# Forgetting attention in fp32r halves, with the next head's projection between its turns

### Which function is being tuned?

```python
def forgetting_attention(q, k, v, lf):
    ...
    cT = jnp.cumsum(lf, axis=1).transpose(0, 2, 1)
    ...
        s = jnp.einsum('bqhd,bkhd->bhqk', qi, k, preferred_element_type=jnp.float32) * scale
        s = s + (ci[..., :, None] - cT[..., None, :])
        s = jnp.where(qpos[:, None] >= kpos[None, :], s, -jnp.inf)
        p = jax.nn.softmax(s, axis=-1)
        return jnp.einsum('bhqk,bkhd->bqhd', p.astype(v.dtype), v)
...
        fq = fx_q.reshape(B, S, FX_HEADS, FX_DH)
        fk = fx_k.reshape(B, S, FX_HEADS, FX_DH)
        fv = fx_v.reshape(B, S, FX_HEADS, FX_DH)
        flf = jax.nn.log_sigmoid(fx_f.astype(jnp.float32) + fx_b_f[l].astype(jnp.float32))
        fx_out = forgetting_attention(fq, fk, fv, flf).reshape(B, S, FX_W)
        x = x + jnp.concatenate([ml_out, fx_out], axis=-1) @ w_out[l]
        ...
        u = jax.nn.relu(rmsnorm(x, ln2[l]) @ w_ff1[l])
        x = x + (u * u) @ w_ff2[l]
```

### Which lines change?

The pairs are unrolled into 8 heads of four steps; a step has two blocks of 128 queries (j, order 3, 0, 2, 1). q and k are split into high and low fp32r parts. One score tile is two fp32r matmuls: rows [q high | q low] against [k high | k high], then [q high | ones, c] against [k low | minus c, ones] (68 rows). The copies onto other partitions are DMAs. The probabilities are turned as before; ACT copies the turned block as the high part and DVE subtracts to get the low part. The weights of the product with V are [V high | V low] (128 columns), the moving data 256 queries of turned high and then low. DVE adds the two output halves; the division by the sum of the probabilities is done at the end by POOL, with the inverses spread over partitions by way of DRAM. The next head's q and k unit is issued 12 matmuls a step between turns, into bank 7. The memory operand is parked in DRAM during the stage. In the FFN the second sweep waits per pair of banks, not for all of them.

```diff
-    ("fx_heads", 4, (1024, 1024)),
+    ("fx_heads", 1, (1024,) * 8),
...
+FX_J = (3, 0, 2, 1)
...
+            def fx_scores(h, s):
...
+                for ab in range(2):
...
+                    for c in range(0, 256 * (j + 1), HB):
+                        w = min(HB, 256 * (j + 1) - c)
+                        out = ps[:, bank + c // HB, at_:at_ + w]
+                        nc.tensor.matmul(out, fx_qa[:, e, qs], fx_ka[:, e, c:c + w], start=True, stop=False)
+                        last = nc.tensor.matmul(out, fx_qb[0:68, e, qs], fx_kb[0:68, e, c:c + w], start=False, stop=True)
...
+            def fx_turn(h, s, cs):
...
+                if 0 in cs:
+                    pe.wait_ge(fx["p"], 2 * k + 2)
...
+                        pe.wait_ge(fx["pl"], g - 1)
...
+            def fx_values(h, s):
...
+                    last = nc.tensor.matmul(out, fx_vs[:, e, kb, :], t[:, at_, cols], start=(x == 0), stop=(x == len(order) - 1))
...
+            for h in range(HEADS):
+                for s in range(4):
+                    j, m = FX_J[s], 2 * h + 3 + s // 2
+                    f0 = 12 * (s % 2)
+                    fx_turn(h, s, range(0, min(2, j + 1)))
+                    if s < 3:
+                        fx_scores(h, s + 1)
+                    elif h + 1 < HEADS:
+                        fx_scores(h + 1, 0)
+                    if j >= 2:
+                        fx_turn(h, s, (2,))
+                    if s or h:
+                        fx_values(*((h, s - 1) if s else (h - 1, 3)))
+                    if m < 2 * HEADS:
+                        fx_half(m, 7, f0, f0 + 6)
+                    if j >= 3:
+                        fx_turn(h, s, (3,))
+                    if m < 2 * HEADS:
+                        fx_half(m, 7, f0 + 6, f0 + 12)
...
+            for h in range(HEADS):
+                for s in range(4):
+                    j = FX_J[s]
+                    following = (h, s + 1) if s < 3 else (h + 1, 0)
+                    fx_turned_low(h, s, range(0, min(2, j + 1)))
+                    m = 2 * h + 2 + s // 2
+                    if s in (0, 2) and 3 <= m < 2 * HEADS:
+                        fx_low_parts(m)
+                    if following[0] < HEADS:
+                        fx_maximum(*following, 0)
+                    if j >= 2:
+                        fx_turned_low(h, s, (2,))
+                    if following[0] < HEADS:
+                        fx_maximum(*following, 1)
+                    if s or h:
+                        fx_take(*((h, s - 1) if s else (h - 1, 3)))
+                    if j >= 3:
+                        fx_turned_low(h, s, (3,))
...
+            act.wait_ge(sw["fx_v"], ST)
+            act.wait_ge(mem_moved, 32)
+            fx_value_high(0)
...
-                               free=lambda o: pe.wait_ge(ff["relu"], i * 8 + 8))
+                               free=lambda o: pe.wait_ge(ff["relu"], i * 8 + (5 + o // 2)))
```

More of the change, by code:

```diff
@@ L375, in load, with fx_loads, copies, inverse @@
                              if not isinstance(n, int) else units_d[n, :, 0:width]).then_inc(w_landed[slot], 16)
+            def fx_loads():
+                n0 = FIRST["fx_heads"]
+                def copies(m):
+                    u, hb = m // 2, m % 2
+                    e, cols = u % 2, slice(hb * HB, hb * HB + HB)
+                    landed = fx["dup0"] if e == 0 else fx["dup1"]
+                    sp.wait_ge(fx["q_hi"], 2 * m + 1)
+                    sp.dma_start(fx_qb[0:64, e, cols].bitcast(F32), fx_qa[0:64, e, cols].bitcast(F32)).then_inc(landed, 16)
+                    sp.wait_ge(fx["q_hi"], 2 * m + 2)
+                    sp.dma_start(fx_ka[0:64, e, cols].bitcast(F32), fx_ka[64:128, e, cols].bitcast(F32)).then_inc(landed, 16)
+                    if hb == 0:
+                        sp.dma_start(fx_qb[66:68, e, :].bitcast(F32), c_d[u]).then_inc(landed, 16)
+                        sp.dma_start(fx_kb[64:66, e, :].bitcast(F32), nc_d[u]).then_inc(landed, 16)
+                def inverse(h):
+                    rows = slice(64 * (h % 2), 64 * (h % 2) + 64)
+                    sp.wait_ge(fx["inv"], h + 1)
+                    sp.dma_start(inv_d[h % 2].rearrange("q p -> p q"), stat[:, 16 + 8 * (h % 2):24 + 8 * (h % 2)],
+                                 allow_slow_non_contiguous=True).then_inc(fx["inv_out"], 16)
+                    sp.wait_ge(fx["inv_out"], 16 * (h + 1))
+                    if h >= 2:
+                        sp.wait_ge(fx["out"], h - 1)
+                    sp.dma_start(fx_inv[rows, :], inv_d[h % 2].rearrange("q p -> (q p)").rearrange("(a c) -> a c", a=1)
+                                 .to_broadcast([64, S])).then_inc(fx["inv_in"], 16)
+                for n in range(n0, n0 + 3):
+                    sp.wait_ge(w_lo_ready, n - 1)
+                    load(n, n % 2, 1024)
+                sp.wait_ge(fx["ones"], 1)
+                for m in range(2):
+                    copies(m)
+                sp.wait_ge(s_norm["lo"], NORM_END["lnmem"])
+                sp.dma_start(memh_d, mem_hi[:, :, :].bitcast(F32)).then_inc(mem_moved, 16)
+                sp.dma_start(meml_d, mem_lo[:, :, :].bitcast(F32)).then_inc(mem_moved, 16)
+                copies(2)
+                for h in range(HEADS):
+                    n = n0 + 3 + h
+                    sp.wait_ge(w_lo_ready, n - 1)
+                    load(n, n % 2, 1024)
+                    for m in (2 * h + 3, 2 * h + 4):
+                        if m < 2 * HEADS:
+                            copies(m)
+                    inverse(h)
+                sp.wait_ge(fx["o"], 4 * HEADS)
+                sp.wait_ge(mem_moved, 32)
+                sp.dma_start(mem_hi[:, :, :].bitcast(F32), memh_d).then_inc(mem_moved, 16)
+                sp.dma_start(mem_lo[:, :, :].bitcast(F32), meml_d).then_inc(mem_moved, 16)
@@ L377, in _ @@
             for name, iterations, widths in SEGMENTS:
                 n0 = FIRST[name]
-                if iterations == 1:
+                if name == "fx_heads":
+                    fx_loads()
+                elif name == "w_out":
+                    for n in range(n0 + 3, n0 + 8):
+                        sp.wait_ge(w_lo_ready, n - 1)
+                        load(n, n % 2, 1024)
+                elif iterations == 1:
                     for u, width in enumerate(widths):
@@ L435, in _, with value_low, normalised @@
             b = FIRST["w_xo"] + 4
-            lows(a + 5, b)
+            n0 = FIRST["fx_heads"]
+            def value_low(h):
+                i, c, e = h // 2, 64 * (h % 2), h % 2
+                pool.wait_ge(fx["vh"], h + 1)
+                nc.gpsimd.tensor_tensor(fx_vs[:, e, :, 64 - c:128 - c], fx_vraw[:, i, :, c:c + 64],
+                                        fx_vs[:, e, :, c:c + 64].bitcast(F32), ALU.subtract).then_inc(fx["vl"], 1)
+            def normalised(h):
+                rows = slice(64 * (h % 2), 64 * (h % 2) + 64)
+                pool.wait_ge(fx["inv_in"], 16 * (h + 1))
+                pool.wait_ge(fx["o"], 4 * h + 4)
+                pool.wait_ge(w_lo_ready, min(n0 + h + 4, n0 + 10))
+                pool.wait_ge(fx["vl"], min(h + 2, 8))
+                nc.gpsimd.tensor_tensor(mix[rows, 4 + h // 2, :], fx_o[rows, :], fx_inv[rows, :], ALU.mult).then_inc(fx["out"], 1)
+                pool.wait_ge(fx["out"], h + 1)
+            lows(a + 5, n0 + 2)
+            value_low(0)
+            value_low(1)
+            low(n0 + 2, n0 % 2)
+            for h in range(HEADS):
+                if h >= 1:
+                    normalised(h - 1)
+                if h <= 6:
+                    low(n0 + h + 3, (n0 + h + 3) % 2)
+                if 1 <= h <= 6:
+                    value_low(h + 1)
+            normalised(7)
+            lows(n0 + 10, b)
             low_held(b, wxo_hi, wxo_lo)
@@ L972, in _, with fx_half @@
-            pe.wait_ge(s_fx["res"], 5)
-            sweep("w_out", "mix", A_hi, A_lo, META, sw["w_out"])
+            n0 = FIRST["fx_heads"]
+            def fx_half(m, bank, lo, hi):
+                u, hb = m // 2, m % 2
+                if lo == 0:
+                    pe.wait_ge(w_lo_ready, n0 + u + 1)
+                    if m >= 3:
+                        pe.wait_ge(fx["q_lo"], 2 * m)
+                cols = slice(META + hb * HB, META + hb * HB + HB)
+                for x in range(lo, hi):
+                    k, q = x // 3, x % 3
+                    w, v = ((w_hi, A_hi), (w_hi, A_lo), (w_lo, A_hi))[q]
+                    last = nc.tensor.matmul(ps[:, bank, :], w[:, (n0 + u) % 2, k * P:(k + 1) * P], v[:, k, cols],
+                                            start=(x == 0), stop=(x == 23))
+                if hi == 24:
+                    last.then_inc(*((fx["half"], 1) if hb == 0 else (unit_done, 1)))
@@ new lines, in fx_turn @@
+            def fx_turn(h, s, cs):
+                k, j = 4 * h + s, FX_J[s]
+                if 0 in cs:
+                    pe.wait_ge(fx["p"], 2 * k + 2)
+                for c in cs:
```

(169 more changed lines are left out.)

109 lines of the change are left out of this document (76 added, 33 removed).

### What does the profiler show before the change?

The page is one execution under the profiler, slowest core; times in us unless marked ns, Lnnn a source line. Parts: engine busy times, 40 slices in busy tenths (PEclk is TensorE's granted clock), DMA queues, the critical chain, the costliest instruction groups (busy, mean ns, idle before and its releaser), DMA issues.

```text
span 2913.1 us, 35547 instructions
## 1 busy us (share of the span) xinstructions
PE 2814.3 (97%) x13860; PEld 2297.5 (79%) x13860; DVE 979.7 (34%) x1258; ACT 920.7 (32%) x1464; POOL 555.1 (19%) x230
## 2 busy tenths in 40 slices
PE   7999999999999999899999999999999999999999
PEld 6777788898888887777687777877687888888887
DVE  3444423654222233735433333232323213122123
ACT  4355531112122124434434444343423112121122
POOL 1000011211222222311110000341012222222221
PEclk9899999999999999999999999999999999999999
DMA  3000001111111113211110002230011111111112
GB/s 121 13 13 13 14 22 51 51 44 37 46 52 44 47 55 118 94 59 37 44 42 18 22 15 79 67 107 29 22 51 44 51 44 51 50 45 51 44 51 87
DMA packets 37747, 141.74 MB, mean 49 GB/s; under 512 B 4052, under 2 KB 4308, under 8 KB 37384
## 3 DMA queue, kind: packets, MB, share of 16 engines
q1 hardware_dynamic: 32688, 115.36, 11.9%
q10 hardware_dynamic: 4952, 24.82, 2.2%
HBM read 131.69 MB, written 8.47 MB: 48 GB/s over the span
## 4 chain that ended last, share of the span: by engine, by line
PE 68%; issue 25%; POOL 3%; DVE 2%; ACT 1%; ACTq 0%; DMA 0%; POOLq 0%; DVEq 0%; SPq 0%
PE ps L454 41%; PE ps L535 13%; PE ps L657 3%; PE ps L554 3%; POOL w_lo L402 3%; PE ps L628 2%; PE ps L646 1%; PE ps L1016 1%; PE ps L513 1%; PE ps L1041 1%; PE ps L477 1%; PE ps L699 0%; PE ps L1057 0%; PE ps L643 0%; DVE stat L2244 0%
## 5 line engine op out<-in xcount | busy, mean ns | idle before, releaser
L402 POOL TENSOR_TENSOR w_lo<-w_raw,w_hi 128x1024 fp32r<-128x1024 f32 x213 | 523.9, 2460 | 2256.0 <-ACT w_hi L1116 2256.0
L454 PE MATMUL ps<-A_hi,w_hi 128*128 128x512 f32 (+2 forms) x2048 | 588.9, 373 | 6.5 <-DVE mla_tmp L1886 1.5
L454 PE MATMUL ps<-A_hi,w_lo 128*128 128x512 f32 (+2 forms) x2048 | 584.1, 371 | 1.5 <-issue 1.5
L454 PE MATMUL ps<-A_lo,w_hi 128*128 128x512 f32 (+2 forms) x2048 | 584.3, 371 | 0.0
L454 PEld LDWEIGHTS ps<-A_hi,w_hi 128*128 128x128 f32 x2048 | 365.7, 189 | 75.3 <-issue 7.2
L454 PEld LDWEIGHTS ps<-A_hi,w_lo 128*128 128x128 f32 x2048 | 367.2, 188 | 68.3 <-issue 1.7
L454 PEld LDWEIGHTS ps<-A_lo,w_hi 128*128 128x128 f32 x2048 | 367.2, 188 | 66.5
L1116 ACT ACTIVATE w_hi<-w_raw 128x1024 fp32r<-128x1024 f32 x213 | 224.6, 1055 | 579.6 <-PE ps L535 405.8
L2200 DVE TENSOR_TENSOR X<-ps,X 128x512 f32<-128x512 f32 x96 | 66.4, 692 | 409.6 <-PE ps L535 355.8
L535 PE MATMUL ps<-w_hi,U_hi 128*128 128x512 f32 x448 | 174.7, 390 | 4.6 <-ACT relu L1710 4.6
L535 PE MATMUL ps<-w_hi,U_lo 128*128 128x512 f32 x448 | 174.3, 389 | 0.0
(11 more groups left out here) (404 smaller groups left out, 3755.6 us busy)
## 6 DMA issues: line engine op xcount, KB each, us to landing
w_raw<-in_units SPq DMA_DIRECT2D x203, 512.0 KB, 3.4
X<-in_x ACTq DMA_DIRECT2D x4, 1024.0 KB, 11.5
X<-in_x ACTq DMA_DIRECT2D x1, 4096.0 KB, 15.0
x_spill<-X ACTq DMA_DIRECT2D x1, 4096.0 KB, 12.2
X<-x_spill ACTq DMA_DIRECT2D x1, 4096.0 KB, 12.2
out<-lnf_xn SPq DMA_DIRECT2D x8, 512.0 KB, 2.6
w_raw<-in_units SPq DMA_DIRECT2D x12, 256.0 KB, 2.6
negm_bc<-negm_rows ACTq DMA_DIRECT2D x4, 512.0 KB, 3.4
```

Of the source, the lines that this page charges most:

```text
L402: nc.gpsimd.tensor_tensor(w_lo[:, slot, :], w_raw[:, slot, :], w_hi[:, slot, :].bitcast(F32), ALU.subtract).then_inc(w_lo_ready, 1)
L454: last = nc.tensor.matmul(out, w[:, slot, o:o + m], v[:, k, cols] if k is not None else v[:, cols], start=(first and j == 0 and q == 0), s ...
```

### How fast was the old version?

| | |
|---|---|
| median of 3 runs | 2912.93 us (2910.96 to 2917.79) |
| the profiled execution: its own time | 2915.07 us |
| its span in the trace | 2913.1 us |
| PE busy | 2814.3 us (97%) |
| PEld busy | 2297.5 us (79%) |
| DVE, ACT, POOL busy | 979.7, 920.7, 555.1 us |
| granted TensorE clock, mean | 0.989 |
| forgetting attention in the trace | about 1525 to 1785 us |

### What was expected?

TensorE was taken to bound the stage, with DVE nearly as full after. Heads 208 us, projections 15 and bubble about 12 make 235 for 262; with w_out gap 4 and FFN 3, about 34 less: 2879, predicted 2877 us, range 2845 to 2900.

### Faster or slower?

Change in run time: -0.17%.

| | before | after |
|---|---|---|
| median, 20 runs each | 2913.86 us (2908.68 to 2920.37) | 2908.27 us (2903.93 to 2914.01) |
| ratio after / before | | 0.9983, 95% interval 0.9977 to 0.9990 |
| span in the trace | 2913.1 us | 2906.4 us |

The kernel is 5.6 us faster, a sixth of the forecast gain. To place the gain, one execution of each is cut at the same work: the end of the fx_v sweep, the first w_out matmul, the last product of the FFN's second sweep with U_hi.

A forecast was written before the change was run, and what follows sets the result against it.

The forecast's parts named there:

- the forecast gain: Whole kernel: about 34 us together, from the attention stage, the gap before w_out and the FFN waits.
- TensorE's work would fall to 24 us a head: Attention heads: TensorE's work falls to some 24 us a head, 190 us in all, not expected to be reached.
- DVE's work: Attention heads: maxima, masks, low parts and outputs, some 21 us a head, making DVE nearly as full as TensorE.
- 26 us a head, 208 us for eight: Attention heads: time expected with stalls included, on TensorE work of some 24 us a head.
- 2 to 3 us a head: Attention heads: stalls from low parts before the next maximum, and maxima and exponentials before the next turn.
- the 15 us ahead of the heads: Start of the attention stage: 15 us of projections standing ahead of the eight heads.
- 12 us of bubble: Ahead of the heads: memory operand leaves for DRAM and first probabilities have nothing beside them, about 12 us.
- The 262 us that I started from: Attention stage before the change, from 1524.5 to the first w_out matmuls near 1787 us, about 262 us.
- the gap of 4 us: End of the attention stage: a gap of about 4 us before w_out is lost.
- the 31 us of gain forecast for the stage: Attention stage: 235 us for 262, 27 less, and a gap of about 4 us before w_out lost.
- The FFN was sized too small, 3 us: FFN: its waits give back up to 4.6 us, taken as 3.
- The other side that I named: Attention steps: serial chain through low part, 8.5 us times 32, kernel about 2943 us; chance of slower 0.05.

### Why was the prediction wrong?

The main cause of the measured outcome: the attention rebuild took 5.5 us of TensorE's busy time out of a head, but put DVE and ACT into a loop with it that TensorE now waits for, and added an idle lead-in, so its stage went from 264.7 to 268.6 us; the 5.6 us of gain are no more than the changed wait in the FFN gives, which alone, in the kernel before, made it 8.7 us faster (2915.41 to 2906.68 us).

The matmul work was estimated well, in the main. I took it that TensorE's work would fall to 24 us a head. In the trace the matmuls start 0.2275 us apart for 512 columns, about 0.12 for 256, and a turn (transposes of probabilities) of eight takes 0.85 us, which gives 10.9 us of projections, 4.7 of scores, 3.8 of turns and 4.7 of values, 24.2 us. PE was however busy 25.9 us a head. Of this 1.7 us most goes with the short waits: a matmul ahead of a wait counts 0.39 us as busy where the next would have started after 0.23, and the one behind it starts about 0.1 us late, as measured at the waits of the FFN; for 22 listed waits in four heads that is an estimated 1.4 us a head. It was not in the sum. DVE's work was sized well, 21 us for 20.3 us measured.

The step that failed was the size of the stalls, "26 us a head, 208 us for eight". The mechanism was named rightly, low parts of q and k ahead of the next maximum, and maximum and exponential ahead of the next turn. But I set 2 to 3 us a head for it, where the trace lists 3.7 us of waits and 1.7 us more of busy time than the matmuls' own pace gives. Measured, a head takes 29.7 us and the eight together 234.1 us, 26 us more than forecast. The forecast was also too high at one place, and that hid a part of the miss: its 24 us for each of eight heads hold the projections of all eight, and the 15 us ahead of the heads count three of these 16 half units, 16.4 us at the measured pace, a second time. Three runs show what the loop is made of. With 1.9 us of DVE work a head taken from the low parts of q and k, a head fell by 1.7 us; with 3.7 us taken from the maxima, by 1.1 us; with 2.4 us of matmuls taken from TensorE, by 1.0 us. No engine is full (DVE 20.3, ACT 15.0, PE 25.9 of 29.7 us); each has a part of the time in which the others wait. With both cuts of DVE's work at once a head still took 29.5 us, as TensorE then waited 6.9 us in four heads for the DMA that copies k, and at a granted clock of 0.94 in a part of them.

The last head shows it without any change. It has no projection matmuls, 10.9 us less for TensorE than a full head, and still takes 26.5 us from its first turn to w_out, with waits and a lower clock in place of the work. In PE's timeline of the kernel after, at the end of the head before it, where the projections have already run out:

```profile
1753.93 1.76 PE L1101 MATMUL ps<-consts,fx_p 128*128 128x128 f32 x7 [5.37 <-ACT fx_p L1792]
1755.34 0.78 PE L1085 MATMUL ps<-fx_ka,fx_qa 128*128 128x512 f32 x1
1755.91 0.63 PE L1086 MATMUL ps<-fx_kb,fx_qb 68*128 68x512 f32 x1
1756.34 0.63 PE L1085 MATMUL ps<-fx_ka,fx_qa 128*128 128x512 f32 x1
...
1758.74 0.34 PE L1122 MATMUL ps<-fx_th,fx_vs 128*128 128x256 f32 x2
```

Behind the wait of 5.37 us the matmuls start 0.43 us apart and no longer 0.23, until 1758.5 us; the granted clock of 1754.0 to 1758.5 us is 0.50, the lower of TensorE's two levels, 1.2 for 2.4 GHz. The prediction put the last head at the same 26 us, right by chance: it had counted projections that this head does not have, and too few waits.

The lead-in, from the end of the sweep that projects V to the first turn of probabilities, was sized too small. I gave it 15 us of projections and 12 us of bubble; it took 34.4 us, 16.4 of them projections (72 matmuls at 0.2275 us). In the other 18.0 us are the three waits of 3.7, 2.4 and 4.6 us, the memory tiles' transposes, the first scores, and the granted clock of 0.66 and 0.82 in its second and third 10 us. The first wait was not foreseen: DVE normalises the memory tiles only behind the low parts of the first unit. With the memory tiles normalised first the lead-in fell by 3.9 us, not more, as the wait for the memory tiles' low parts grew from 2.4 to 4.1 us.

The end of the stage was counted twice. The 262 us that I started from already ran to the first w_out matmul, and the gap of 4 us ahead of it was then taken off again. The base itself is 264.7 us when it is measured from the end of the sweep that projects V. Together: heads 26.1 us, lead-in 7.4 us, the gap counted twice 4 us, less 2.7 us for the base, make 34.8 us; taken from the 31 us of gain forecast for the stage they leave, within rounding, the 3.9 us that it lost. The sum itself gave 2879 us; the forecast of 2877 us has no term for the other 2 us.

The FFN was sized too small, 3 us for 5.6 us in the trace and 8.7 us of median when its wait alone was changed from all pairs of banks to each pair by itself. The records list four waits with 4.6 us, but matmuls on either side of one started 1.50 to 1.59 us apart for 0.23 us without it, and the next one 0.31 to 0.34 us later, which makes some 1.4 us for each. The other 3 us of median lie ahead of w_out, in code that this change leaves alone, or between executions, and stay open: the interval of the median's gain begins at 5.8 us.

The other side that I named, every step a serial chain of 8.5 us, did not come about: of the steps of one head only one is near it (8.4 us), and the mean is 7.4 us.

### What carries over to other kernels?

When TensorE's work is cut in a loop that other engines feed, lay out one period in time for all engines, in the order in which each is told to work, and read the period from the longest way round, not from the sum of the busiest engine. Here the work that stood ahead of both the next maximum and the next matmuls cost nearly its full length (1.7 of 1.9 us a head), and other work of the same engine a third of it (1.1 of 3.7 us). And time each part of a combined change by itself: here one line in the FFN alone gave no less than the whole, and the rebuild of the attention added nothing to it.

### What did the runs show of the hardware?

An operation of DVE on half of the partitions costs as much as on all: 64x512 took 684 and 693 ns, 128x512 took 688 ns, and 64x64 took 217 to 226 ns. Splitting q and k over partition halves thus made four operations at full price out of 2 x 512 columns of work. The Trainium skill, "VectorE: DVE Perf Modes", in "Why tensor_reduce can't reduce along partition axis", says that DVE streams along the free dimension with every partition a lane of its own; the trace agrees.

The fp32r product with V at 256 columns starts every 0.12 us, so with a 128x128 weight load in front of every matmul the time still goes nearly by the columns (half of 0.2275 us is 0.114).

A small store can hold a queue longer than a large load. In the stage of after, the store of a head's inverses to DRAM, 4 KB with the elements turned from partitions into rows, takes twice as long to land as a unit of weights:

```profile
w_raw<-in_units SPq DMA_DIRECT2D x8, 512.0 KB, 5.4
inverse_rows<-stat SPq DMA_DIRECT2D x8, 4.0 KB, 10.6
```

(issues, KB each, median us from issue to landing.) SP waits for it before it issues anything else.

After waits of 3.7 to 5.4 us the granted clock had fallen (0.50 from 1534 to 1540 us and from 1754.0 to 1758.5 us), and the half-speed matmuls behind them cost as much again: the eight 512-column scores behind the wait of 5.37 us took 3.4 us where eight at full clock take 2.0 us. The Trainium skill, "TensorE: Matmul & The Clock Gate", Part 1, describes such a gate between 1.2 and 2.4 GHz, set by how busy the array has been; by that rule a wait is dearer than its length, and the trace agrees.
